# A two-layer hybrid decoder trunk: reordered first stage, sigmoid gates beside the last attention head, other pairs of pooling windows

### Which function is being tuned?

```python
h = rms_norm(x, ln_pre_even)
q, k, v, u, g = split(h @ w_in)          # 1024, 1024, 1024, 1024, 2048 channels
a  = stick_breaking_attention(q, k, v)   # 8 heads of 128
po = multiscale_pool(u)                  # 4 groups of 256 channels, windows 2, 4, 8, 16
y = concatenate([a, po]) * silu(g)
x = x + rms_norm(y @ w_out, ln_post_even)

# in the attention, for every head:
beta = sigmoid(q.k / sqrt(128))
A[t, s] = beta[t, s] * prod_{s<j<t} (1 - beta[t, j])      # s < t
# in the pooling, for every group:
pooled = (cumsum[t] - cumsum[t - window]) / count - u
po = (pooled @ pool_w) * pool_scale
```

### What was edited?

The first stage keeps seven input tiles in place of three (four of them lie in a part of the gate buffer that is filled later), writes the squares to a tile of their own, normalises block n+1 before block n is transposed, lets VectorE alone evacuate the transposes, and hands out the first block of gates in units, one behind each token block. The gates beside the last head compute Sigmoid on ScalarE and multiply on VectorE, in place of Silu, and start at the fifth step of the head. The pooling takes the windows in the pairs (16, 2) and (8, 4); its linear weights and the weights of two windows are loaded during the last head. The last linear step of the pooling, and the load of the next norm's gains, are issued inside the first token block of the output projection.

```diff
@@ -244,7 +244,6 @@
         chs = k.chan()
         cst, cstb = place("cst", [128, 416], F32, 77024)
         k.dma(sp, [(cst[:], cst_d)], chs, writes=[cstb])
-        k.dma(sp, [(fm[:], fm_d)], k.chan(), writes=[fmb])
         k.op(dve, lambda: V.tensor_copy(out=identb[:], in_=cst[:, 0:128]), reads=[cstb], writes=[cb_])
         k.op(dve, lambda: V.tensor_copy(out=negm[:], in_=cst[:, 128:256]), reads=[cstb], writes=[cb_])
         k.op(dve, lambda: V.tensor_copy(out=bones[:], in_=cst[:, 256:384]), reads=[cstb], writes=[cb_])
@@ -271,6 +270,20 @@
             k.op(act, lambda: A.activation(out=dst, in_=ss, func=AF.Sqrt, scale=1.0 / D, bias=epsc[:, 0:1]),
                  reads=[b, epsb], writes=[b])
             k.op(dve, lambda: V.reciprocal(out=dst, in_=dst), reads=[b], writes=[b])
+
+        def tr_pe(xn, xnb, b0, b1):
+            for hf, bk in enumerate((b0, b1)):
+                pv = banks[bk].bitcast(BF16)
+                fns = [lambda q=q: T.transpose(pv[:, q * 128:(q + 1) * 128],
+                                               xn[:, (hf * 8 + q) * 128:(hf * 8 + q + 1) * 128], identb[:])
+                       for q in range(8)]
+                k.op(pe, fns, reads=[xnb, cb_], writes=[bankb[bk]])
+
+        def ev_dve(dst, i, dstb, b0, b1):
+            for hf, bk in enumerate((b0, b1)):
+                src = banks[bk].bitcast(BF16).rearrange("p (a b) -> p a b", a=8)
+                k.op(dve, lambda: V.tensor_copy(out=dst[:, hf * 8:hf * 8 + 8, i * 128:(i + 1) * 128], in_=src),
+                     reads=[bankb[bk]], writes=[dstb[i][hf]])
 
         def tr_evac(xn, xnb, dst, i, dstb, b0, b1):
             for hf, (bk, eng) in enumerate(((b0, act), (b1, dve))):
@@ -303,14 +316,18 @@
         wgs = [place("wg", [128, 16, 512], BF16, 16384 * j) for j in range(2)]
         wgc = [k.chan(), k.chan()]
         xt = [place("xt", [128, 2048], F32, 32768 + 8192 * j) for j in range(3)]
-        xc = [k.chan() for _ in range(3)]
+        for j in range(4):
+            xt.append((nc.alloc_sbuf_tensor_at("xq%d" % j, [128, 2048], F32, offset=R1o + 32768 + 8192 * j), Buf()))
+        for c in range(8, 16):
+            for tg in range(4):
+                yb[c][tg].old = [xt[3 + (c - 8) // 2][1]]
+        xc = [k.chan() for _ in range(7)]
         gpre, gpreb = place("gpre", [128, 2048], F32, 57344)
         xn = [place("xn", [128, 2048], BF16, 65536 + 4096 * j) for j in range(2)]
         gch = k.chan()
 
-        def gate_load(b, t, tb, ch, pieces=1, after=None):
-            if pieces == 1:
-                k.dma(pool, [(t[:, :, 0:512], wview(w0g[b]))], ch, writes=[tb])
+        def gate_load(b, t, tb, ch):
+            k.dma(pool, [(t[:, :, 0:512], wview(w0g[b]))], ch, writes=[tb])
 
         def gate_unit(b, t, tb, cc, tg, bk):
             c = b * 4 + cc
@@ -324,58 +341,89 @@
 
         def st_load(n):
             i = 15 - n
-            t, tb = xt[n % 3]
-            k.dma(sp, [(t[:], x_in[i * 128:(i + 1) * 128, :])], xc[n % 3], writes=[tb])
-            if n == 0:
-                k.dma(sp, [(gpre[:], gb_d[0])], gch, writes=[gpreb])
-
-        def st_norm(n):
+            t, tb = xt[n % 7]
+            k.dma(sp, [(t[:], x_in[i * 128:(i + 1) * 128, :])], xc[n % 7], writes=[tb])
+
+        def st_sq(n):
             i = 15 - n
-            t, tb = xt[n % 3]
+            t, tb = xt[n % 7]
             xnt, xnb = xn[n % 2]
-            k.op(act, lambda: A.activation(out=xnt[:], in_=t[:], func=AF.Square, accum_out=stat[:, i:i + 1]),
-                 reads=[tb], writes=[xnb, ssb[i]])
+            k.op(act, lambda: A.activation(out=sqd[:], in_=t[:], func=AF.Square, accum_out=stat[:, i:i + 1]),
+                 reads=[tb], writes=[sqdb, ssb[i]])
             rstd_of(stat[:, i:i + 1], stat[:, 16 + i:17 + i], ssb[i])
+
+        def st_stt(n):
+            i = 15 - n
+            t, tb = xt[n % 7]
+            xnt, xnb = xn[n % 2]
             k.op(dve, lambda: V.scalar_tensor_tensor(out=xnt[:], in0=t[:], scalar=stat[:, 16 + i:17 + i], in1=gpre[:],
                                                      op0=MUL, op1=MUL), reads=[tb, ssb[i], gpreb], writes=[xnb])
-            tr_evac(xnt, xnb, R0, i, h0b, (2 * n) % 4, (2 * n + 1) % 4)
-
-        for n in range(3):
+
+
+        st_load(0)
+        k.dma(sp, [(gpre[:], gb_d[0])], gch, writes=[gpreb])
+        for n in range(1, 7):
             st_load(n)
+        k.dma(sp, [(fm[:], fm_d)], k.chan(), writes=[fmb])
+        sqd, sqdb = place("sqd", [128, 2048], BF16, 73728)
         wg0, wg0b = wgs[0]
         for p_ in range(4):
-            pool.wait(xt[min(p_, 2)][1].w)
+            pool.wait(xt[p_ // 2][1].w)
             k.dma(pool, [(wg0[:, p_ * 4:p_ * 4 + 4, :], w0g[0][p_ * 4:p_ * 4 + 4].rearrange("dc p c -> p dc c"))],
                   wpc[p_], writes=[wpb[p_]])
+        pool.wait(xt[6][1].w)
+        gate_load(1, wgs[1][0], wgs[1][1], wgc[1])
+        pend = []
+
+        def g0_bank(cc, tg):
+            return 2 + ((3 - tg) * 4 + cc) % 6
+
+        def g0_act(tg):
+            for cc in range(4):
+                bk = g0_bank(cc, tg)
+                k.op(act, lambda: A.activation(out=y0(cc, tg * 512, (tg + 1) * 512), in_=banks[bk], func=AF.Silu),
+                     reads=[bankb[bk]], writes=[yb[cc][tg]])
+
+        def first_piece(p_):
+            for cc in range(4):
+                bk = g0_bank(cc, 3)
+                fns = [lambda dc=dc: T.matmul(banks[bk], lhsT=wg0[:, dc, cc * 128:(cc + 1) * 128],
+                                              rhs=R0[:, dc, 1536:2048], start=(dc == 0), stop=(dc == 15))
+                       for dc in range(p_ * 4, p_ * 4 + 4)]
+                k.op(pe, fns, reads=[wpb[p_]] + tgb(h0b, 3), writes=[bankb[bk]])
+            if p_ == 3:
+                g0_act(3)
+
+        def g0_unit(cc, tg):
+            proj(g0_bank(cc, tg), wg0, wg0b, cc * 128, R0, tgb(h0b, tg), tg * 512)
+            if cc == 3:
+                g0_act(tg)
+
+        st_sq(0)
+        st_stt(0)
         for n in range(16):
-            st_norm(n)
-            if n + 3 < 16:
-                st_load(n + 3)
-            if n == 4:
-                gate_load(1, wgs[1][0], wgs[1][1], wgc[1])
+            i = 15 - n
+            if n + 1 < 16:
+                st_sq(n + 1)
+                st_stt(n + 1)
+            tr_pe(xn[n % 2][0], xn[n % 2][1], 0, 1)
+            ev_dve(R0, i, h0b, 0, 1)
+            if n + 7 < 16:
+                st_load(n + 7)
+            if pend:
+                pend.pop(0)()
             if n % 4 == 3:
                 tg = 3 - n // 4
                 if tg == 3:
-                    for p_ in range(4):
-                        for cc in range(4):
-                            bk = 4 + cc
-                            fns = [lambda dc=dc: T.matmul(banks[bk], lhsT=wg0[:, dc, cc * 128:(cc + 1) * 128],
-                                                          rhs=R0[:, dc, 1536:2048], start=(dc == 0), stop=(dc == 15))
-                                   for dc in range(p_ * 4, p_ * 4 + 4)]
-                            k.op(pe, fns, reads=[wpb[p_]] + tgb(h0b, 3), writes=[bankb[bk]])
-                            if p_ == 3:
-                                k.op(act, lambda: A.activation(out=y0(cc, 1536, 2048), in_=banks[bk], func=AF.Silu),
-                                     reads=[bankb[bk]], writes=[yb[cc][3]])
-                    for b_ in wpb:
-                        for s_, t_ in b_.r.items():
-                            wg0b.r[s_] = t_
+                    pend += [lambda p_=p_: first_piece(p_) for p_ in range(4)]
                 else:
-                    for cc in range(4):
-                        gate_unit(0, wg0, wg0b, cc, tg, 4 + cc)
+                    pend += [lambda cc=cc, tg=tg: g0_unit(cc, tg) for cc in range(4)]
+        for f in pend:
+            f()
         gate_load(2, wgs[0][0], wgs[0][1], wgc[0])
         for cc in range(4):
             for tg in (3, 2, 1, 0):
-                gate_unit(1, wgs[1][0], wgs[1][1], cc, tg, next_bank(4, 8))
+                gate_unit(1, wgs[1][0], wgs[1][1], cc, tg, next_bank(0, 8))
 
 
         wh = [place("wh", [128, 16, 384], BF16, 41024), place("wh", [128, 16, 384], BF16, 28736)]
@@ -542,8 +590,20 @@
                 if h + 1 < 8:
                     units = head_units(h + 1)
                 else:
+                    g3sg = []
+
                     def g3_unit(cc, tg):
-                        gate_unit(3, g3["t"], g3["b"], cc, tg, pj_bank())
+                        if not g3sg:
+                            g3sg.extend(place("g3s", [128, 512], F32, 65600 + 2048 * j) for j in range(2))
+                        bk = pj_bank()
+                        c = 12 + cc
+                        sg, sgb = g3sg[tg % 2]
+                        proj(bk, g3["t"], g3["b"], cc * 128, R0, tgb(h0b, tg), tg * 512)
+                        k.op(act, lambda: A.activation(out=sg[:], in_=banks[bk], func=AF.Sigmoid),
+                             reads=[bankb[bk]], writes=[sgb])
```

(43 more changed lines are left out.)

### What did one profiled run look like?

The page is one execution under the profiler, slowest core; times in us unless marked ns, Lnnn a source line. Parts: engine busy times, 40 slices in busy tenths (PEclk is TensorE's granted clock), DMA queues, the critical chain, the costliest instruction groups (busy, mean ns, idle before and its releaser), DMA issues.

```text
span 2425.7 us, 39685 instructions; the slowest of 8 cores (2416.0 to 2425.7 us)
## 1 busy us (share of the span) xinstructions
PE 2231.6 (92%) x13732; PEld 1178.2 (49%) x13732; DVE 1017.5 (42%) x1236; ACT 763.6 (31%) x1424; POOL 617.9 (25%) x612
## 2 busy tenths in 40 slices
PE   3449999999999977989999999999899999999997
PEld 2224456666677643434444455554344444444443
DVE  2320027877777633583444322223743232232222
ACT  3331115555555674113333222223300000002221
POOL 0000005555555532112333233341000000002333
PEclk9669999999999988999999999999999999999999
DMA  9214202222222023284444442346452222472434
GB/s 213 87 69 61 26 1 28 28 28 28 28 28 36 12 27 62 35 118 143 139 139 140 79 70 44 61 70 92 96 90 37 35 35 35 70 105 109 170 139 157
DMA packets 124305, 180.15 MB, mean 74 GB/s; under 512 B 22736, under 2 KB 104912, under 8 KB 113360
## 3 DMA queue, kind: packets, MB, share of 16 engines
q0 software_dynamic: 99296, 71.83, 22.4%
q1 hardware_dynamic: 24816, 105.78, 13.4%
HBM read 199.08 MB, written 33.55 MB: 96 GB/s over the span
## 4 chain that ended last, share of the span: by engine, by line
PE 82%; DVE 5%; DMA 4%; ACT 3%; issue 3%; POOL 1%; SPq 1%; DVEq 0%; ACTq 0%; POOLq 0%
PE ps L265 40%; PE ps L680 17%; PE ps L432 8%; PE ps L450 5%; PE ps L814 3%; PE ps L526 3%; PE ps L514 2%; PE ps L491 2%; DVE xn L339 2%; PE ps L278 1%; ACT xn L336 1%; DMA yp<-Rc 1%; DMA pw<-pw 1%; DMA xr<-x1s 1%; DVE PA L608 1%
## 5 line engine op out<-in xcount | busy, mean ns | idle before, releaser
L265 PE MATMUL ps<-R,w1s 128*128 128x512 bf16 x2048 | 442.2, 379 | 0.0
L506 POOL TENSOR_TENSOR At<-Cr 128x512 bf16<-128x512 f32 (+1 forms) x320 | 289.9, 911 | 383.0 <-DVE Cr L502 303.3
L265 PE MATMUL ps<-R,wg 128*128 128x512 bf16 x1472 | 332.7, 388 | 12.1 <-ACT gs L861 9.2
L265 PEld LDWEIGHTS ps<-R,w1s 128*128 128x128 bf16 x2048 | 200.4, 98 | 241.6
L432 PE MATMUL ps<-R,wh 128*128 128x512 bf16 x1024 | 252.0, 379 | 0.0
L700 POOL TENSOR_TENSOR xr<-xr,tmp 128x512 f32<-128x512 f32 x128 | 162.2, 1267 | 345.3 <-DVE tmp L697 172.4
L502 DVE TENSOR_TENSOR_SCAN Cr<-ps,Cr,zer 128x512 f32<-128x512 f32 (+1 forms) x192 | 207.8, 1082 | 86.2 <-ACT ps L497 65.6
L265 PEld LDWEIGHTS ps<-R,wg 128*128 128x128 bf16 x1472 | 145.6, 100 | 191.4 <-issue 29.4
L497 ACT ACTIVATE ps<-ps 128x512 f32<-128x512 f32 (+1 forms) x320 | 166.0, 519 | 199.6 <-PE ps L491 103.5
L265 PE MATMUL ps<-R,w1c 128*128 128x512 bf16 x1024 | 225.7, 379 | 1.9 <-DVE tmp L697 1.9
L502 DVE TENSOR_TENSOR_SCAN Cr<-ps,zer 128x512 f32<-128x512 f32 (+3 forms) x128 | 143.4, 1122 | 79.2 <-ACT ps L497 65.5
(11 more groups left out here) (115 smaller groups left out, 2427.3 us busy)
## 6 DMA issues: line engine op xcount, KB each, us to landing
xt<-x SPq DMA_DIRECT2D x16, 1024.0 KB, 6.4
xr<-x SPq DMA_DIRECT2D x16, 1024.0 KB, 7.8
x1s<-xr SPq DMA_DIRECT2D x16, 1024.0 KB, 5.5
w1s<-w1s POOLq DMA_DIRECT2D x8, 2048.0 KB, 17.1
xr<-x1s SPq DMA_DIRECT2D x16, 1024.0 KB, 7.0
out<-xr SPq DMA_DIRECT2D x16, 1024.0 KB, 4.8
wh<-w0h POOLq DMA_DIRECT2D x8, 1536.0 KB, 15.7
w1c<-w1c POOLq DMA_DIRECT2D x8, 1024.0 KB, 12.5
```

The lines of the kernel that those rows point to most:

```text
L265: fns = [lambda dc=dc: T.matmul(banks[b][:, 0:n], lhsT=w[:, dc, c0:c0 + 128], rhs=rhs[:, dc, lo:lo + n], start=(dc == 0), stop=(dc == 15)) ...
L506: k.op(pool, lambda: G.tensor_tensor(out=a[:, 0:n], in0=C[:, 512 * c:512 * c + n], in1=C[:, 512 * c + 1:512 * c + 1 + n], op=SUB), reads=[ ...
```

### What were the times without the change?

| | |
|---|---|
| time, median of 3 | 2429.54 us |
| the profiled execution | 2427.19 us, span of its slowest core 2425.7 us |
| busy: TensorE, VectorE, ScalarE, GpSimd | 92%, 42%, 31%, 25% |
| TensorE busy in 40 slices of the span, in tenths | 3449999999999977989999999999899999999997 |
| granted TensorE clock in the same slices, in tenths | 9669999999999988999999999999999999999999 |
| chain that ended last, by engine | TensorE 82%, VectorE 5%, DMA 4%, ScalarE 3% |

### What did the forecast say?

It took the kernel, where changed, as bound by chains holding up TensorE, not by TensorE's work. Savings of 70 us (first stage), 25 (last head), 9 and 8 (pooling) make 112 us: 2317 us predicted, range 2285 to 2350.

### Faster or slower?

Change in run time: -4.2%.

The changed kernel takes 2330.79 us (median; lowest 2323.19), against 2429.24 us for the kernel before: a ratio of 0.9582, with a 95% interval of 0.9536 to 0.9627. That is 98.5 us by the medians; the forecast was 2317 us, 2285 to 2350. Some executions fell into a slower state of the chip (one of four for this kernel, 2372.64 us, and one for the kernel before, 2841.0): the medians count them, the ratios and their intervals do not.

The account below looks back on a forecast made before the run.

Parts of the forecast that it names:

- the first stage was a chain, with TensorE idle behind it: First stage: each block's steps run one after another; transposes' engine idle 105.3 of the first 200 us behind VectorE's scaling.
- the stage would end 70 us earlier, bound by TensorE from the fifth block on: First stage: TensorE the bound from the fifth block, about 5.8 us a block; stage ends near 132 us, 70 earlier.
- The first block of gates, forecast to end near 132 us: First stage's end: blocks, last four gate units and two ScalarE stalls end near 132 us, against about 201.5 before.
- the first four blocks by 38 us: First stage: the first four token blocks done by an estimated 38 us, before twelve TensorE-bound blocks taking 70 us.
- starvation by the seven loads in flight: First stage, slow case: seven loads starve the first blocks; with two other conditions, near 2450 us, chance of slower 0.01.
- two stalls where ScalarE turns to Silu for the gates would cost some 8 us: First stage: two ScalarE stalls at the switches to Silu add some 8 us to the stage.
- about 25 of 36 us of table loads in the last head were exposed: Last head: using Sigmoid removes 14 and 14 table loads of 1.28 us, 36 us on ScalarE, 25 counted as exposed.
- the pooling would give 17 us, 9 from the early weights and 8 from pairing wide with narrow windows and hiding the last linear step: Pooling: early weight load removes 9.0 us of waiting; fewer VectorE operations and the hidden last linear step give 8 us.
- the last head's gates, waiting for VectorE too, might hold both their PSUM banks and so stop TensorE: Last head, slow case: gates hold both banks; with starved blocks and low clock, near 2450 us, chance of slower 0.01.

### Why was the forecast right, and where it was off?

The main cause of the measured outcome: in the first stage TensorE no longer stands still while ScalarE and VectorE normalise a block, because each block is normalised one ahead and gate matmuls of earlier blocks are put behind each block's transposes. TensorE's wait for the scaling fell from 105.5 to 15.1 us on one core (new waits took back 40.2, 21.4 for the first gate weights and 18.8 for the evacuation), and the attention heads start 249.6 us in, where they started at 312.1. With the old first stage put back alone the kernel took 2385.74 us, and the heads started at 313.8 us: the stage is some 62 of the 103 us that this core gained. The forecast had no term for TensorE's clock: with fewer gaps it was granted at 0.95 of full speed in place of 0.85 up to the first head, at 0.98 in place of 0.93 in the last head and at 0.99 in place of 0.94 in the pooling, and the matmuls there took 8.6, 6.7 and 4.9 us less, some 20 of the 103. Point by point:

- **That the first stage was a chain, with TensorE idle behind it: right.** It was read from 105.3 us of idle time before the transposes. What was not foreseen is which of the new pieces breaks the chain. With three input tiles, the heads start at 230.8 us with both pieces, at 239.3 us without the look-ahead of one block, and at 270.6 us with the gates in bulk again. So the spread gate units bring 39.8 us and the look-ahead 8.5, each beside the other. They are not the whole of the 81.3 us from 312.1, because each can stand in for much of the other: without the look-ahead 72.8 us are left, without the spread units 41.5. In both the evacuation on VectorE alone and the separate tile for the squares are included, which no run put back by themselves; their share stays open.
- **That the stage would end 70 us earlier, bound by TensorE from the fifth block on: the size was off, 62.5 us, and the bound was wrong for half of the way.** The first block of gates, forecast to end near 132 us, ended near 139 on this core, and up to 82 us TensorE followed the gate weights and the input, not its own work. The estimate took a block from rows at a partly lower clock (about 5.8 us; it was 0.89 + 3.47 = 4.4 at the full clock) and the first four blocks by 38 us (their transposes were done by 32), both too long; and it had no term at all for the first gate weights. These cost TensorE 21.4 us of waiting: issued between 9 and 17 us, the last quarter was used only at 77 us. That these errors nearly cancelled is luck. The forecast had named starvation by the seven loads in flight, but for the input blocks and as an unlikely case; it hit the weights above all. Holding the input blocks back until the weights had landed brought the kernel to 2307.66 us, and three input tiles in place of seven to 2303.85 us, so the deeper prefetch, a part of the change, takes 18.8 us from its gain (the heads start at 249.6 us with seven tiles and at 230.8 with three).
- **That two stalls where ScalarE turns to Silu for the gates would cost some 8 us: about right.** TensorE's waits for the evacuation come to 18.8 us, and 6.7 of them lie at the two switches. The other 12.1, for which the forecast had no term, lie in the first blocks: VectorE evacuates a block only after it has scaled the next one, and ScalarE waited for the input of the blocks after the first, 18.7 us in all.
- **That about 25 of 36 us of table loads in the last head were exposed: somewhat high.** The head became 21.4 us shorter. With Silu put back, and the gates' later start kept, 31 loads of 1.28 us came back and the head took 115.6 us in place of 96.5. So the function costs 19.1 us, about half of the loads' 39.7 (the 36 were 28 loads, those of a window that missed the head's start): 10.6 us as waits of TensorE and 8.5 us as slower matmuls (a granted clock of 0.91 against 0.98). The Trainium skill, "ScalarE: Activation LUTs", section "What ACT_TABLE_LOAD costs", gives 1283 ns for a load and a drain of about the same size beside it; the load agrees with 1283 ns here, and no run here shows the drain by itself.
- **That the pooling would give 17 us, 9 from the early weights and 8 from pairing wide with narrow windows and hiding the last linear step: about right, 20.4, with a term missing.** On the same core the wait for the weights was 5.9 us (9.0 on the slowest) and those for linear steps, behind VectorE, 8.7. Of the other 5.8 us, 0.9 are four matmuls that moved into the output projection, and 4.9 came with the clock: before, it was granted at 0.70 in the 10 us behind the wait for the weights and at 0.75 in the last 13 us, around the waits for VectorE; after, at 1.00 in all but the first 14 us. The forecast had no term for that. How the 20.4 us divide between the early load, the pairs and the hidden last step was read from the traces and not run.
- **That the last head's gates, waiting for VectorE too, might hold both their PSUM banks and so stop TensorE: it didn't happen.** TensorE's waits in this head fell from 26.5 to 12.2 us, though VectorE took on 11.1 us of products.

The sum was 112 us against 103.2 on this core. By the slowest core, the executions that nothing disturbed took 2323.2 to 2323.7 us, some 105 us under the 2429 of before. The medians differ by 98.5 us only, because that of the changed kernel, 2330.79, lies halfway to an execution of 2337.93 us, in which two cores lost time in the second layer's output projection.

### What carries over to other kernels?

When a matmul engine waits for a chain of other engines, put independent matmuls behind each link before making the chain itself overlap: here the first brought 39.8 us and the second 8.5, each beside the other. Prefetch as deep as the wait demands and no deeper: before the change no input block but the first was waited for, and with seven in flight in place of three the small weight transfer that was needed first came late, at a cost of 18.8 us. Beside work that runs all the time on ScalarE, compute a gate with the function that is already loaded and let another engine multiply; here that was worth 19.1 us.

### What did the runs show of the hardware that was not expected?

Two DMA queues that are busy together do not share by bytes. In the first 60 us of the changed kernel the queue of the input moved 14.61 MB in 2241 packets, and that of the weights 1.66 MB in 1664: 1.3 times the packets, 8.8 times the bytes. From 18 to 60 us, when both queues had transfers under way all the time, the packets were as many in one as in the other, with 6.7 times the bytes (queue, packets, MB, share; core 7):

```profile
q1 hardware_dynamic: 1544, 10.28, 73.7%
q0 software_dynamic: 1542, 1.53, 29.1%
```

With three input tiles, so at most three input loads in flight, the same stretch had 1335 packets of the input and 2389 of the weights. By the Trainium skill, "DMA: Bandwidth & Descriptors", section "Queues, rings and completion order", a DMA engine takes turns between the queues packet by packet; the counts from 18 to 60 us agree with that. Smaller input packets or larger weight packets were not tried.

In the profiled execution of the changed kernel the cores 0 and 1 ended at 2333.5 and 2336.5 us, the other six at 2314.8 to 2321.6 us. Reads of the stored first layer in the second output projection, on core 0 and then on core 2 (issues, KB each, median us to landing):

```profile
xr<-x1s SPq DMA_DIRECT2D x15, 1024.0 KB, 8.7
```

```profile
xr<-x1s SPq DMA_DIRECT2D x16, 1024.0 KB, 6.9
```

By the medians a read took 1.8 us longer, and GpSimd waited 138.2 us for them on core 0, 40.1 us on core 2. That both cores are slowed at once by each other's transfers is only argued; three further executions of the kernel took some 2323 us, and the cause stays open.
